# A reordered prologue: constants, memory tiles and a bias row in a hybrid decoder layer

## The edit

SyncE loads `gpre` ahead of the second tile of x. ScalarE runs a small Gelu on a constant before the first square, squares the memory's tiles between the columns of group 1 and takes the exponentials of the bias and sinks behind the v columns. TensorE and VectorE take the memory's tiles between the v columns. GpSimd issues the second piece of the input weights behind the third `rms`, and does the memory's `rms` before the v statistics. The spatial bias row, before a matmul of ones into PSUM and a copy, comes as a broadcast [128, 512] array from DRAM.

```diff
 sync:
         q.dma_start(out=ident_f, in_=ident_d).then_inc(d_ident, 16)
+        q.dma_start(out=gpre[:], in_=gpre_d).then_inc(d_gpre, 16)
         for n in range(1, 4):
             load_x(q, n)
-        q.dma_start(out=gpre[:], in_=gpre_d).then_inc(d_gpre, 16)
...
-        q.dma_start(out=bsrow, in_=bsrow_d).then_inc(d_bsrow, 16)
+        q.dma_start(out=bsb, in_=bsb_d).then_inc(d_bsb, 16)
 tensor:
-            q.wait_ge(d_bsrow, 16)
-            q.wait_ge(v_hT, 12)
-            q.matmul(out=bk[B_D][:], lhsT=ones_f, rhs=wsm, start=True, stop=True)
-            q.matmul(out=bk[B_S1][:], lhsT=ones_f[0:1, :], rhs=bsrow, start=True, stop=True).then_inc(p_bias, 1)
+            q.matmul(out=bk[B_D][:], lhsT=ones_f, rhs=wsm, start=True, stop=True).then_inc(p_bias, 1)
...
-        for j in G_V:
+        for i, j in enumerate(G_V):
+            transposes(8 + i)
             project(0, j)
         project(0, G_SV)
-        project(0, G_Z[4])
-        project(0, G_Z[5])
-        transposes(8)
-        transposes(9)
-        project(0, G_Z[6])
-        transposes(10)
-        project(0, G_Z[7])
-        transposes(11)
+        for c in range(4, 8):
+            project(0, G_Z[c])
 scalar:
+        q.wait_ge(g_mh, 1)
+        q.activation(out=warm[:], in_=mhalf[:], func=AF.Gelu_apprx_tanh)
...
-        for j in (0, 1, 2, 3, 5):
+        project(1, 0)
+        for i, j in enumerate((1, 2, 3, 5)):
+            square(8 + i)
             project(1, j)
         for t in range(4):
             project(0, G_V[t])
-        square(8)
+        q.wait_ge(d_ebias, 16)
+        q.activation(out=EBT[:], in_=EBT[:], func=AF.Exp).then_inc(a_const, 1)
+        q.wait_ge(d_sinks, 16)
+        q.activation(out=esink[:], in_=esink[:], func=AF.Exp).then_inc(a_const, 1)
         project(0, G_SV)
-        square(9)
-        project(0, G_Z[4])
-        square(10)
-        project(0, G_Z[5])
-        square(11)
-        project(0, G_Z[6])
-        project(0, G_Z[7])
+        for c in range(4, 8):
+            project(0, G_Z[c])
...
         project(0, G_Z[1])
-        q.wait_ge(d_ebias, 16)
-        q.activation(out=EBT[:], in_=EBT[:], func=AF.Exp).then_inc(a_const, 1)
-        q.wait_ge(d_sinks, 16)
-        q.activation(out=esink[:], in_=esink[:], func=AF.Exp).then_inc(a_const, 1)
 vector:
         normalise(0)
-        normalise(1)
         q.wait_ge(d_gpre, 16)
         hT_out(0)
+        normalise(1)
         normalise(2)
...
-        stats(0)
-        stats(1)
-        vhat_out(0)
-        vhat_out(1)
-        stats(2)
-        stats(3)
-        vhat_out(2)
-        vhat_out(3)
         q.wait_ge(d_gmem, 16)
         normalise(8)
         normalise(9)
         hT_out(8)
         normalise(10)
         hT_out(9)
+        stats(0)
         normalise(11)
         hT_out(10)
+        stats(1)
+        vhat_out(0)
         hT_out(11)
+        vhat_out(1)
+        stats(2)
+        stats(3)
+        vhat_out(2)
+        vhat_out(3)
...
-        q.tensor_copy(out=biasA[:], in_=bk[B_S1][:]).then_inc(v_bias1, 1)
-        q.wait_ge(v_bias1, 1)
+        q.wait_ge(d_bsb, 16)
         for g in range(4):
...
-                                       scalar=vbcol[:, g:g + 1], in1=biasA[:, gs], ...)
+                                       scalar=vbcol[:, g:g + 1], in1=bsb[:, gs], ...)
 gpsimd:
         load_win(0)
+        for ja in range(3):
+            rms(ja)
         load_win(1)
-        for ja in range(4):
-            rms(ja)
+        rms(3)
...
         load_win(6)
+        for ja in range(8, 12):
+            rms(ja)
         for n in range(4):
             rstd(n)
-        for ja in range(8, 12):
-            rms(ja)
```

More of the change, by code:

```diff
@@ L98, in build_program @@
     cmask_d = din("cmask", [P, 512])
-    bsrow_d = din("bsrow", [1, 512])
+    bsb_d = din("bsb", [P, 512])
     ebias_d = din("ebias", [P, 1024])
@@ L130, in build_program @@
     junk = sb("junk", [P, D], BF16)
+    warm = sb("warm", [P, 4])
     ssA = ring("ssA", [P, 1], F32, 4)
@@ L167, in build_program @@
     ones_f = xd[1][:, 640:768]
-    bsrow = tO[0:1, 0:512]
+    bsb = tO[:, 0:512]
     memT = Em[0][:].rearrange("p h m c -> p (h m) c")
@@ L187, in build_program @@
     d_sinks, d_ebias, d_emask = sem("d_sinks"), sem("d_ebias"), [sem("d_emask0"), sem("d_emask1")]
-    d_wsT, d_cmask, d_vbcol, d_bsrow = sem("d_wsT"), sem("d_cmask"), sem("d_vbcol"), sem("d_bsrow")
+    d_wsT, d_cmask, d_vbcol, d_bsb = sem("d_wsT"), sem("d_cmask"), sem("d_vbcol"), sem("d_bsb")
     p_tr, p_pj, p_mkv, p_lg = sem("p_tr"), sem("p_pj"), sem("p_mkv"), sem("p_lg")
@@ L198, in build_program @@
         sem("v_sp"), sem("v_E"), sem("v_den"), sem("v_rden"), sem("v_pvs"), sem("v_rdm"), sem("v_pvm"), sem("v_ctr"))
-    v_o, v_fin, v_ident, v_wsm, v_wsT, v_bias, v_bias1, v_ebt = (
-        sem("v_o"), sem("v_fin"), sem("v_ident"), sem("v_wsm"), sem("v_wsT"), sem("v_bias"), sem("v_bias1"), sem("v_ebt"))
+    v_o, v_fin, v_ident, v_wsm, v_wsT, v_bias, v_ebt = (
+        sem("v_o"), sem("v_fin"), sem("v_ident"), sem("v_wsm"), sem("v_wsT"), sem("v_bias"), sem("v_ebt"))
+    g_mh = sem("g_mh")
     g_ms, g_ra, g_rr, g_va, g_rs, g_ya, g_s2, g_p2, g_r2, g_ones = (
@@ L948, in vector @@
         q.wait_ge(d_vbcol, 16)
-        q.tensor_copy(out=biasA[:], in_=bk[B_S1][:]).then_inc(v_bias1, 1)
-        q.wait_ge(v_bias1, 1)
+        q.wait_ge(d_bsb, 16)
         for g in range(4):
             gs = slice(g * P, (g + 1) * P)
-            r = q.scalar_tensor_tensor(out=biasA[:, gs], in0=bk[B_D][:, gs], scalar=vbcol[:, g:g + 1], in1=biasA[:, gs],
+            r = q.scalar_tensor_tensor(out=biasA[:, gs], in0=bk[B_D][:, gs], scalar=vbcol[:, g:g + 1], in1=bsb[:, gs],
                                        op0=ALU.mult, op1=ALU.add)
@@ L1055, in v_tiles @@
             return [4 * s + G_V.index(j) for s, j in groups if j in G_V]
-        q.memset(mhalf[:], -0.5)
+        q.memset(mhalf[:], -0.5).then_inc(g_mh, 1)
         q.wait_ge(d_xa[0], 16)
         load_win(0)
+        for ja in range(3):
+            rms(ja)
         load_win(1)
-        for ja in range(4):
-            rms(ja)
+        rms(3)
         load_win(2)
@@ L1167, in _prep_shared @@
     d["cmask"] = f(np.broadcast_to(cm[:, None, :], (P, 4, P)).reshape(P, 512))
-    d["bsrow"] = f(np.asarray(b_spatial)[0].reshape(1, 512))
+    d["bsb"] = f(np.broadcast_to(np.asarray(b_spatial)[0].reshape(1, 512), (P, 512)))
     jp = np.arange(P)[:, None, None]
```

## The program it belongs to

```python
h = rms_norm(x, pre_norm_g)
a_u, a_v, sq, sk, sv, mq, z = split(h @ w_in)             # 2816 columns
y_a = gelu(a_u) * (tril(w_s) @ layer_norm(gelu(a_v)) + b_s)   # chunks of 128, 4 groups
y_b = sliding_window_attention(sq, sk, sv, sinks, rel_bias)   # window 128, 4 heads
mk, mv = split(rms_norm(mem, mem_norm_g) @ w_mem_kv)          # 256 memory tokens
y_c = memory_cross_attention(mq, mk, mv)
x = x + rms_norm((concat(y_a, y_b, y_c) * silu(z)) @ w_out, post_norm_g)
```

## Baseline

| | before |
|---|---|
| time, median of 3 runs | 566.75 us (566.19 to 567.59) |
| profiled execution: its own time, span of its slowest core | 566.39 us, 564.9 us |
| spans of the eight cores | 560.1 to 564.9 us |
| TensorE matmul busy | 507.3 us (90%) |
| VectorE busy | 357.7 us (63%) |
| ScalarE busy | 353.4 us (63%) |
| GpSimd busy | 170.4 us (30%) |
| TensorE busy from 0 to 125 us | 95.57 us |

### Profiler output for the unedited kernel

The page is one execution under the profiler, slowest core; times in us unless marked ns, Lnnn a source line. Parts: engine busy times, 40 slices in busy tenths (PEclk is TensorE's granted clock), DMA queues, the critical chain, the costliest instruction groups (busy, mean ns, idle before and its releaser), DMA issues.

```text
span 564.9 us, 11827 instructions; the slowest of 8 cores (560.1 to 564.9 us)
## 1 busy us (share of the span) xinstructions
PE 507.3 (90%) x3224; PEld 245.7 (44%) x3224; DVE 357.7 (63%) x990; ACT 353.4 (63%) x591; POOL 170.4 (30%) x289
## 2 busy tenths in 40 slices
PE   1689798799999999999999999999999999998673
PEld 1343473444454445444454445444544445443231
DVE  1440754478567865685678745785668668676664
ACT  4152616779667866786667867795678647585310
POOL 3630520234223421333124422342134214241321
PEclk9998989899999999999999999999999999999887
DMA  8999994444533454465445554345435322323233
GB/s 186 187 222 262 167 212 75 94 132 120 141 102 89 130 135 104 118 132 132 130 120 133 123 132 126 70 128 142 116 95 132 95 76 75 113 75 114 74 113 112
DMA packets 52082, 71.10 MB, mean 126 GB/s; under 512 B 28977, under 2 KB 38321, under 8 KB 52018
## 3 DMA queue, kind: packets, MB, share of 16 engines
q1 hardware_dynamic: 41042, 59.34, 38.2%
q0 software_dynamic: 10976, 11.01, 12.8%
HBM read 56.18 MB, written 16.78 MB: 129 GB/s over the span
## 4 chain that ended last, share of the span: by engine, by line
PE 61%; issue 11%; ACT 11%; DVE 9%; POOL 3%; DMA 2%; DVEq 0%; ACTq 0%; SPq 0%; POOLq 0%
PE bk L315 29%; PE bk L483 15%; PE bk L322 6%; DVE sb_vhat L804 3%; PE bk L409 2%; PE bk L331 2%; ACT L646 2%; ACT sb_junk L589 2%; DVE sb_tO L878 2%; DMA sb_xa<-x 2%; POOL sb_rs L1027 2%; ACT L602 1%; ACT sb_junk L668 1%; DVE sb_xs L762 1%; PE bk L452 1%
## 5 line engine op out<-in xcount | busy, mean ns | idle before, releaser
L315 PE MATMUL bk<-sb_hT,sb_win_bf 128*128 128x512 bf16 x1088 | 259.8, 384 | 4.1 <-DVE sb_hT L772 3.2
L315 PEld LDWEIGHTS bk<-sb_hT,sb_win_bf 128*128 128x128 bf16 x1088 | 100.6, 99 | 113.4 <-issue 14.1
L483 PE MATMUL bk<-sb_wout_bf,sb_yT 128*128 128x512 bf16 x512 | 125.2, 389 | 7.4 <-DVE sb_yT L867 4.4
L483 PEld LDWEIGHTS bk<-sb_wout_bf,sb_yT 128*128 128x128 bf16 x512 | 48.2, 99 | 69.7 <-issue 20.7
L878 DVE TENSOR_TENSOR sb_tO<-bk,sb_gpost 128x512 f32<-128x512 f32 x64 | 43.6, 686 | 46.9 <-ACT sb_junk L668 46.3
L1035 POOL TENSOR_TENSOR sb_yT<-sb_tA,sb_gu 128x512 bf16<-128x512 f32 x32 | 50.1, 1565 | 75.5 <-DVE sb_tA L823 69.2
L668 ACT ACTIVATE sb_junk<-bk 128x512 bf16<-128x512 f32 x64 | 38.2, 597 | 50.4 <-PE bk L483 47.2
L322 PE MATMUL bk<-sb_win_bf,sb_hT 128*128 128x512 bf16 x256 | 60.1, 380 | 0.0
L884 DVE SCALAR_TENSOR_TENSOR sb_xd<-sb_tO,sb_r,sb_xd 128x1024 f32<-128x1024 f32 x32 | 41.8, 1308 | 23.6 <-POOL sb_r L1048 21.5
L1043 POOL TENSOR_SCALAR sb_r<-sb_ss 128x1 f32<-128x1 f32 x32 | 10.9, 340 | 113.4 <-ACT sb_junk L668 113.3
L833 DVE TENSOR_TENSOR sb_E<-sb_E,sb_EBT 128x512 bf16<-128x512 f32 (+1 forms) x64 | 44.8, 741 | 0.1
(11 more groups left out here) (87 smaller groups left out, 607.6 us busy)
## 6 DMA issues: line engine op xcount, KB each, us to landing
sb_xd<-x SPq DMA_DIRECT2D x32, 512.0 KB, 4.3
out<-sb_xd SPq DMA_DIRECT2D x32, 512.0 KB, 3.3
sb_xa<-x SPq DMA_DIRECT2D x28, 512.0 KB, 5.7
sb_win_bf<-win POOLq DMA_DIRECT2D x4, 1024.0 KB, 32.6
sb_xa<-x POOLq DMA_DIRECT2D x4, 512.0 KB, 16.2
sb_xa<-mem SPq DMA_DIRECT2D x4, 512.0 KB, 9.4
sb_wout_bf<-wout POOLq DMA_DIRECT2D x2, 1024.0 KB, 17.2
sb_wmem_bf<-wmem POOLq DMA_DIRECT2D x1, 1024.0 KB, 29.5
```

The source lines that it names most:

```text
L315: r = q.matmul(out=o[:], lhsT=win_bf[:, k, col:col + P], rhs=hT[s % 2][:, k, :], start=(k == 0), stop=(k == 7))
L483: r = q.matmul(out=o[:], lhsT=yT[n % 3][:, k, :], rhs=wout_bf[:, k, half * 512:(half + 1) * 512], start=(k == 0), stop=(k == 7))
```

## Expected

TensorE, about nine tenths busy, was taken as the bound in steady steps, with other engines holding the prologue. Gains of 1.5, 3 and 1.5 us sum to 6.0, cut to 5.25 for the weight stream: 561.5 us, range 558.5 to 564.5.

## Timing with the edit

New time over old: 1.0086, so slower.

| | before | after |
|---|---|---|
| ratio of after to before | | 1.0086, 95% interval 1.0056 to 1.0116 |
| times | 563.65 to 567.59 us | 569.71 to 571.62 us |
| profiled execution: span of its slowest core | 564.9 us | 570.1 us |
| spans of the eight cores | 560.1 to 564.9 us | 563.2 to 570.1 us |
| TensorE matmul busy | 507.3 us (90%) | 506.7 us (89%) |

The times leave out executions in which one die ran at a lower clock; the median over all eight of after, 579.7 us, contains four of those. The kernel is slower by 0.86%, while it does the same work: the busy times agree within 2 us. The difference is waiting. The metric is the slowest core's: in the two profiled executions the mean of the eight spans grew by 3.1 us (562.4 to 565.5) and the slowest by 5.2, so a part of the loss is that the cores lie further apart. Why they do was not tested.

What follows compares the result with a forecast made beforehand.

Steps and rivals of the forecast that it cites:

- The z columns cannot start before their weights, which land just as they are wanted: At the z columns after the memory tiles: their weights were taken to land just when wanted, at 62.99 us.
- the 0.75 us taken off for the weight stream: Deduction from the summed gain of 6.0 us, leaving 5.25, because the weight stream is busy until about 87 us.
- The pre-norm constant ahead of three tiles brings 1.5 us.: Prologue: loading the constant earlier lets the first tile's 1.23 us scaling run while the second tile is awaited; 1.5 us.
- The memory tiles between the v columns bring 3 us net.: TensorE's waits for memory tiles and a slow column, 5 us, go; later v eviction and ScalarE work return part; net 3.
- The exponentials and the bias matmul bring 1.5 us.: Ahead of the memory logits: a 1.06 us exponential and 1.12 us of bias-row matmuls go, less table loads; 1.5 us.
- The slower way, memory tiles landing too late and holding VectorE.: Late memory tiles delay the v statistics and, through two v buffers, stop TensorE longer than before: 569 us; chance of slower 0.04.

## Review

### Why the prediction was wrong

The main cause of the measured 0.86% is that the stream of weights came late. The first piece of the weights for the z columns landed at 71.5 us instead of 62.4 (mean of the eight cores), and TensorE stood still 5.5 us ahead of those columns instead of 0.7 (8.38 on the slowest core). Two edits made it late. The memory tiles, taken earlier, freed their buffers earlier, so tiles 8 and 9 of x and the broadcast norm weights were loaded from 53 us on instead of 69, in the middle of the weights; the second weight piece, issued at 13.2 us instead of directly behind the first, left the weight queue dry. With only that piece put back the kernel took 567.55 us (ratio 1.0024); with the loads also held until the last input weights had landed, 561.51 (0.9912). In that order the piece is worth 0.62% and the loads 1.12%, against a gain of 0.88% from all else. The piece deferred alone in the kernel before cost 0.66%, and the later loads held alone there brought nothing clear (0.9989, interval 0.9971 to 1.0007).

Point by point, as the prediction had it:

- *"The z columns cannot start before their weights, which land just as they are wanted"*, and the 0.75 us taken off for the weight stream. This is the step that failed. It read the landing of 62.99 us as a fixed time and asked only whether compute would outrun it. The landing was itself moved by the change, by 9.1 us on the mean. What the prediction did not trace is what an earlier memory tile lets go: the next load into its buffer, and behind it the rest of SyncE's list. Those loads cost 1.12%. Nor did it price the moved weight piece, which cost 0.62%.
- *The pre-norm constant ahead of three tiles brings 1.5 us.* Wrong: nothing. The idle time was rightly read as the wait for the constant, and the first scaling did begin earlier, at 10.16 instead of 12.45 us on core 7. But the fourth tile's square began at 12.60 instead of 11.92 us and the first projection at 19.75 instead of 19.24 (means of the eight cores); with the second weight piece put back and the later loads held it began at 19.09. The fourth tile holds the start, so that idle time was not on the path.
- *The memory tiles between the v columns bring 3 us net.* The mechanism was right. With the weights on time, the stretch from group 1's first column to the memory matmuls shrank from 33.7 to 29.1 us (means), by 4.6 us. The v evictions did come later, as said, but cost little.
- *The exponentials and the bias matmul bring 1.5 us.* Right. On the slowest core of each, from the first memory matmul to the memory logits behind ScalarE's last long wait TensorE took 26.06 us before (77.40 to 103.46), 24.55 in the changed kernel (84.14 to 108.69) and 24.54 with the loads held (72.66 to 97.20).
- *The slower way, memory tiles landing too late and holding VectorE.* Not what happened: their squares ran between group 1's columns from 49.7 us on, without a wait for a load, and on the slowest core the last v column was evicted at 67.83 us, 7 us before the z columns got their weights.

The forecast of 561.5 us is nearly the time of the same compute with the second piece issued early again and the later loads kept behind the weights, 561.51. That the sum agrees so closely is partly luck: one term of it was nothing and another half as large again. Nor did all of the gain reach the end, as the prediction took for granted: the first output projection began 5.7 us earlier (112.1 instead of 117.8, means), and the time fell by 5.0 (0.88%).

### What to carry to other kernels

When a step is moved earlier, list what it frees and which loads wait for that, and ask which transfer they will meet; a prefetch that is wanted much later (tile 8 of x, loaded at 53 us, was first read at 105 on core 7) can be held by a wait on the last transfer that is wanted now. Hold it behind the whole urgent stream: held behind a part, it only collides with the next part. The issue of a long transfer is not free to move either: the queue must not run dry while the DMAs are what the prologue waits for.

### What the runs showed of the hardware

Two queues with work shared the DMA engines nearly evenly in time, 57.0% and 44.3%, in the changed kernel between 60 and 64 us on core 7, although TensorE was about to wait for only one of them; the weights' queue fell from 0.52 MB before to 0.28 MB in those 4 us, and from 0.72 to 0.28 in the next 4.

A wait for weights cost more than its length. With TensorE idle for 8.38 us up to 74.83 us on core 7, the granted clock was 0.50 from 72 to 77 us, which is the lower of TensorE's two levels (1.2 of 2.4 GHz), and 0.83 on the mean from 77 to 85:

```profile
72.00:77.00 5.00, 2.17 (x6) 0.83 (x7) 1.53 (x5) 0.00 (x0) 1.79 (x3) 0.50 1.15 189
77.00:85.00 8.00, 8.00 (x36) 3.72 (x35) 0.00 (x0) 3.67 (x5) 0.00 (x0) 0.83 1.14 160
```

(The columns are as in the stretches above.) The 32 z matmuls took 9.47 us there. With the second piece put back and the loads held to the last weights they took 7.38 us on the same core, behind 1.49 us of idle and at a granted clock of 1.00: the lower clock cost 2.1 us. A shorter wait can cost it too: in that run core 6 idled 2.03 us, its granted clock was 0.50 from 66 to 68 us, and its 32 matmuls took 8.75 us.
